# One projection stream, tiled weights, reordered seams and a GpSimd sum ahead of the ones pass in a hybrid decoder block

### What is the reference?

```python
mod = (c_act @ w_ada[l] + b_ada[l])[:, None, :]
shift1, scale1, gate1, shift2, scale2, gate2 = jnp.split(mod, N_MOD, axis=-1)
h = rmsnorm(x, g_norm_mix[l]) * (1.0 + scale1) + shift1
proj = h @ w_in[l]                          # (B,S,9728)
q, k, v, cb, cc, cx, g_a, g_b = jnp.split(proj, split_pts, axis=-1)
# 12 heads of 128 in 3 groups with (window, dilation) = (128,1), (512,4), (2048,16)
...
p = jnp.exp(scores - m)
denom = jnp.sum(p, axis=-1, keepdims=True)  # over the previous and the current block of 128 keys
o = jnp.einsum('brnhqk,brnkhe->brnqhe', p, vw.astype(jnp.float32))
...
y_attn = o_attn.reshape(B, S, ATTN_OUT_WIDTH).astype(x.dtype) @ w_branch_attn[l]
u = causal_short_conv(cc * cx, conv_w[l])
y_conv = (cb * u) @ w_branch_conv[l]
merged = jax.nn.sigmoid(g_a + ba) * y_attn + jax.nn.sigmoid(g_b + bb) * y_conv
x = x + gate1 * (merged @ w_out[l])
h2 = rmsnorm(x, g_norm_mlp[l]) * (1.0 + scale2) + shift2
x = x + gate2 * (jnp.square(jax.nn.relu(h2 @ w_mlp_in[l])) @ w_mlp_out[l])
return rmsnorm(x, g_norm_final)
```

### What was edited?

- The q/k projection units of all heads form one stream, one unit a pair, 18 units ahead of the pair (`LEAD`); the convolution's 24 units follow in the last 18 pairs.
- Where a pair has a previous and a current key block for both query blocks (108 of 192 pairs), GpSimd adds the two blocks' probabilities into a bf16 tile `PS`, and TensorE takes one pass of 256 columns through the ones, not two.
- GpSimd's modulation sums are dealt out at two operations a pair.
- All weights are laid out on the host in the order of their tiles, and each tile is loaded by one or two DMAs, not three or four; `w_ada` has a fourth buffer at the start, in halves.
- Seams: gates 0 and 1 of the first tile do both sigmoid products before the branch products; w1 and w2 tiles are requested and summed at other places; ScalarE copies the first MLP product one step earlier; in the first group of the last product, the products that need no VectorE sum come first where possible.

```diff
+LEAD = 18
...
         for gp in range(192):
...
-            for n in self.units(hi, pm):
-                if hi < 11:
-                    self.pe_proj(E, hi + 1, n)
-                else:
-                    self.pe_conv(E, 0, n, self.fill)
+            if gp + LEAD < 192:
+                self.pe_proj(E, *divmod(gp + LEAD, 16))
+            for n in self.conv_units(gp):
+                self.pe_conv(E, 0, n, self.fill)
             self.pe_pv(E, gp)
...
-        for f in range(8):
+        for f in range(2):
+            self.pe_sigmoids(E, 0, f)
+        for f in range(2):
+            self.pe_branches(E, 0, f)
+        for f in range(2, 8):
             self.pe_gate(E, 0, f)
...
         if not s0:
-            E.matmul(pb[:, 256:512], lhsT=self.onesb, rhs=pt4[:, :, 0, :], start=True, stop=False)
-            mm = E.matmul(pb[:, 256:512], lhsT=self.onesb, rhs=pt4[:, :, 1, :], start=False, stop=True)
+            E.wait_ge(self.sem('ps'), self.sums(gp + 1))
+            mm = E.matmul(pb[:, 256:512], lhsT=self.onesb, rhs=self.PS[gp % 3], start=True, stop=True)
...
+    def conv_units(self, gp):
+
+        n, c = LEAD, gp - 192 + LEAD
+        return range((c * 24 + n - 1) // n, ((c + 1) * 24 + n - 1) // n) if c >= 0 else ()
...
+        products = [('P1', 0, fl[:, :, ta], 'a', 0), ('P6', 4, s2, 'x', 3), ('P2', 1, fh[:, :, ta], 'a', 0),
+                    ('P7', 5, s3, 'x', 0), ('P5', 2, s1, 'y', 0), ('P4', 6, fh[:, :, tb], 'x', 0), ('P3', 3, s4, 'y', 4)]
+        if g == 0:
+            products[1:3] = products[2:0:-1]
...
+        if n == 0:
+            self.act_p1(E, 0)
         for m, (name, at) in enumerate((('P2', None), ('P5', 2), ('P4', 0), ('P3', 1))):
+            if m == 3 and n < 31:
+                self.act_p1(E, n + 1)
...
-                if G == 3 and i:
-                    for q in ((), (0,), (1,), (2, 3), (4,), (5,), (6,), (7,))[i]:
+                if G == 3:
+                    for q in ((), (), (0,), (1,), (2, 3), (4,), (5,), (6,))[i]:
                         self.dve_w2(E, q)
-        self.dve_f_sums(E, 0)
+                    if i == 5:
+                        self.dve_f_sums(E, 0)
+        self.dve_w2(E, 7)
         self.dve_w2(E, 8)
...
+            if hi < 4 and pm:
+                for i in range(30 * hi + 2 * pm - 2, 30 * hi + 2 * pm):
+                    self.pool_ada(E, *divmod(i, 15))
...
+            if not self.pair(gp)[2]:
+                pt4 = self.PT[gp % 3].rearrange('p (b t q) -> p b t q', b=2, t=2)
+                E.wait_ge(sem('pt'), gp + 1)
+                if gp >= 3:
+                    self.wait_full(E, ('pv', gp - 3))
+                E.tensor_tensor(out=self.PS[gp % 3], in0=pt4[:, :, 0, :], in1=pt4[:, :, 1, :], op=ALU.add).then_inc(sem('ps'), 1)
...
         p, n, _ = self.wtile[q]
-        w = self.io['w1'].rearrange('(k p) n -> p k n', p=128)
-        c0, c1, size = p * 128, (p + 16) * 128, n * 128
-        for at, k0, col in ((0, 0, c0), (3, 0, c1), (2, 4, c1), (1, 4, c0)):
-            E.dma_start(out=self.w1t[q][:, at], in_=w[:, k0:k0 + 4, col:col + size]).then_inc(self.sem('w1_%d' % q), 16)
+        E.dma_start(out=self.w1t[q][:, 0:4].rearrange('p q k n -> p (q k n)'),
+                    in_=self.io['w1'][:, p:p + n].rearrange('p j q k n -> p (j q k n)')).then_inc(self.sem('w1_%d' % q), 16)
...
         for p in range(j, j + n):
             self.wait_full(E, ('P3', 3, p))
-        w = self.io['w2'].rearrange('(j p) n -> p j n', p=128)
-        for at, j0, col in ((0, j, 0), (4, j, 512), (6, j + 16, 512), (2, j + 16, 0)):
-            E.dma_start(out=self.w2t[q][:, :, at, :], in_=w[:, j0:j0 + n, col:col + 512]).then_inc(self.sem('w2_%d' % q), 16)
+        for at in (0, 2):
+            E.dma_start(out=self.w2t[q][:, :, at:at + 2, :], in_=self.io['w2'][:, j:j + n, at:at + 2, :]
+                        ).then_inc(self.sem('w2_%d' % q), 16)
...
         for cg in range(4):
-            if cg == 3:
-                E.wait_ge(sem('adA'), 8)
-            E.dma_start(out=self.wst[cg % 3], in_=io['w_ada'][:, cg * 512:(cg + 1) * 512].rearrange('(k p) n -> p k n', p=128)
-                        ).then_inc(sem('wst%d' % (cg % 3)), 16)
+            for h in range(2):
+                E.dma_start(out=self.wst[cg][:, 4 * h:4 * h + 4, :], in_=io['w_ada'][cg][:, 4 * h:4 * h + 4, :]
+                            ).then_inc(sem('wst%d' % (2 * cg + h)), 16)
```

More of the change, by code:

```diff
@@ L52, in dram @@
         io = self.io = {}
[L53 to L56, removed]
+        for name, shape in (('x', [S, D]), ('ccol', [128, 8]), ('w_ada', [12, 128, 8, 512]), ('cols', [128, 48]),
+                            ('brow', [1, 2 * D]), ('gfin', [128, D]), ('wqk', [N_HEADS, 128, 8, 2, 128]),
+                            ('wv', [3, 128, 8, 512]), ('wcv', [2, 128, 3, 8, 512]), ('wg', [4, 128, 28, 256]), ('bgate', [128, 16]),
+                            ('convw', [128, 24]), ('w_out', [128, 8, D]), ('w1', [128, 16, 4, 4, 128]),
+                            ('w2', [128, 16, 4, 512]), ('abias', [N_HEADS, 128, 512]), ('ident', [128, 128])):
             io[name] = nc.dram_tensor(name, list(shape), F32, kind='ExternalInput').ap()
@@ L112, in sbuf @@
         self.PT = [bf16(188 + i, 512) for i in range(3)]
+        self.PS = [bf16(k, 256).rearrange('p (b q) -> p b q', b=2) for k in (191, 191.5, 206.5)]
         self.bias4 = [f32(192 + 2 * i, 512) for i in range(2)]
@@ L228, in pe @@
         self.turn = 0
-        for n in range(16):
-            self.pe_proj(E, 0, n)
+        for u in range(LEAD):
+            self.pe_proj(E, *divmod(u, 16))
         self.pe_scores(E, 0)
@@ L390, in pe_pv, with sums @@
         mm.then_inc(self.full[b], 1)
+    def sums(self, gp):
+        return sum(1 for i in range(gp) if not self.pair(i)[2])
     def pe_conv(self, E, t, n, bank):
@@ L405, in pe_gate, with pe_sigmoids, pe_branches @@
     def pe_gate(self, E, t, f):
[L406 to L409, removed]
+        self.pe_sigmoids(E, t, f)
+        self.pe_branches(E, t, f)
+    def pe_sigmoids(self, E, t, f):
+        (wb, wg), c = self.wgt[f // 2], slice(128 * (f % 2), 128 * (f % 2) + 128)
+        h = self.hc[t % 2]
+        if t == 0 and f % 2 == 0:
+            E.wait_ge(self.sem('wg%d' % (f // 2)), 32)
+        for m, name in ((0, 'ga'), (8, 'gb')):
             b = self.take(E, (name, t, f))
             for k in range(8):
-                mm = E.matmul(self.psf(b), lhsT=w[:, m + k, :], rhs=h[:, k, :], start=k == 0, stop=k == 7)
+                mm = E.matmul(self.psf(b), lhsT=wg[:, m + k, c], rhs=h[:, k, :], start=k == 0, stop=k == 7)
             mm.then_inc(self.full[b], 1)
+    def pe_branches(self, E, t, f):
+        (wb, wg), c = self.wgt[f // 2], slice(128 * (f % 2), 128 * (f % 2) + 128)
         b = self.take(E, ('yc', t, f))
@@ L417, in pe_gate @@
         for k in range(8):
-            mm = E.matmul(self.psf(b), lhsT=w[:, 4 + k, :], rhs=self.yT[:, k, :], start=k == 0, stop=k == 7)
+            mm = E.matmul(self.psf(b), lhsT=wb[:, 4 + k, c], rhs=self.yT[:, k, :], start=k == 0, stop=k == 7)
         mm.then_inc(self.full[b], 1)
@@ L423, in pe_gate @@
         for k in range(4):
-            mm = E.matmul(self.psf(b), lhsT=w[:, k, :], rhs=self.oTc[:, k, :], start=k == 0, stop=k == 3)
+            mm = E.matmul(self.psf(b), lhsT=wb[:, k, c], rhs=self.oTc[:, k, :], start=k == 0, stop=k == 3)
         mm.then_inc(self.full[b], 1)
@@ L479, in pe_mlp_out @@
         banks = {}
[L480 to L482 removed]
+        products = [('P1', 0, fl[:, :, ta], 'a', 0), ('P6', 4, s2, 'x', 3), ('P2', 1, fh[:, :, ta], 'a', 0),
+                    ('P7', 5, s3, 'x', 0), ('P5', 2, s1, 'y', 0), ('P4', 6, fh[:, :, tb], 'x', 0), ('P3', 3, s4, 'y', 4)]
+        if g == 0:
+            products[1:3] = products[2:0:-1]
+        for name, wi, rows, bank, count in products:
             if count:
@@ L490, in pe_mlp_out @@
                 if g == 0 and c == 0 and wi == 0:
-                    E.wait_ge(self.sem('w2_%d' % q), 64)
-                if g == 0 and c == 0 and wi == 1:
+                    E.wait_ge(self.sem('w2_%d' % q), 32)
+                if g == 0 and c == 0 and wi == 4:
                     E.wait_ge(self.sem('w2s'), 4 * q + 4)
@@ L521, in act @@
         self.act_bias(E, 0)
-        for n in range(16):
-            if n % 2 == 0:
-                self.act_proj(E, 0, n)
+        for u in range(0, LEAD, 2):
+            self.act_proj(E, *divmod(u, 16))
         for gp in range(192):
@@ L535, in act @@
                 self.act_ada(E, 2 * hi - 1)
[L536 to L540, removed]
+            u = gp + LEAD
+            if u < 192 and (g or u % 2 == 0):
+                self.act_proj(E, *divmod(u, 16))
+            for n in self.conv_units(gp):
+                self.act_conv(E, 0, n)
             if j and g == 0 and pm < 8:
@@ L793, in dve @@
                     self.dve_row(E, i)
-        for n in range(16):
-            if n % 2 == 1:
-                self.dve_proj(E, 0, n)
+        for u in range(1, LEAD, 2):
```

(74 more changed lines are left out.)

102 lines of the change are left out of this document (39 added, 63 removed).

### What does the profiler show before the change?

One profiled execution on the slowest core, in us unless ns is written; L12 is line 12 of the kernel. 1 busy time (PEld: TensorE's weight loads), 2 busy tenths in 40 slices (PEclk: granted clock), 3 DMA queues, 4 the chain that ended last, 5 costly groups with the idle time before them and its releaser, 6 DMA issues.

```text
span 2538.3 us, 36964 instructions; the slowest of 8 cores (2517.2 to 2538.3 us)
## 1 busy us (share of the span) xinstructions
PE 2325.1 (92%) x11720; PEld 1127.3 (44%) x11720; DVE 1353.7 (53%) x1925; ACT 811.1 (32%) x1408; POOL 730.9 (29%) x802
## 2 busy tenths in 40 slices
PE   2899989898987799999999999978999986999998
PEld 2455544454544344444444444433444432444443
DVE  3442345565655544535445354667677675565554
ACT  1552343445452313123132231334444431111111
POOL 0000175400001121121211212424455563544544
PEclk9999998999999999999999999989999998999999
DMA  9642845225219421121111210955323377445442
GB/s 245 163 166 75 249 125 163 79 47 109 57 40 154 107 64 67 75 76 67 42 67 76 75 67 26 164 121 135 129 75 122 95 162 179 166 166 182 175 174 99
DMA packets 185075, 293.49 MB, mean 116 GB/s; under 512 B 38324, under 2 KB 138420, under 8 KB 176824
## 3 DMA queue, kind: packets, MB, share of 16 engines
q1 hardware_dynamic: 109080, 246.04, 27.9%
q0 software_dynamic: 74080, 41.95, 13.2%
q10 hardware_dynamic: 1728, 3.15, 0.4%
HBM read 231.33 MB, written 101.71 MB: 131 GB/s over the span
## 4 chain that ended last, share of the span: by engine, by line
PE 76%; DMA 6%; DVE 5%; issue 4%; ACT 4%; POOL 2%; SPq 1%; DVEq 0%; ACTq 0%; POOLq 0%
PE ps L494 15%; PE ps L401 13%; PE ps L470 11%; PE ps L339 9%; PE ps L412 9%; PE ps L418 4%; PE ps L222 4%; PE ps L435 4%; DMA big<-w_ada 2%; PE ps L424 2%; DMA big<-w 2%; DMA big<-x 1%; DVE big L955 1%; SPq L1432 1%; POOL big L1274 1%
## 5 line engine op out<-in xcount | busy, mean ns | idle before, releaser
L470 PE MATMUL ps<-big 128*128 128x512 bf16 x1792 | 404.1, 389 | 45.1 <-DVE big L1108 35.2
L494 PE MATMUL ps<-big 128*128 128x512 bf16 x1792 | 390.2, 381 | 17.0 <-DMA big<-w 17.0
L339 PE MATMUL ps<-big 128*128 128x512 bf16 x1536 | 364.4, 385 | 0.0
L401 PE MATMUL ps<-big 128*128 128x512 bf16 x1536 | 337.9, 381 | 6.0 <-DMA big<-hTd 6.0
L470 PEld LDWEIGHTS ps<-big 128*128 128x128 bf16 x1792 | 177.8, 100 | 270.8 <-issue 72.0
L494 PEld LDWEIGHTS ps<-big 128*128 128x128 bf16 x1792 | 175.8, 98 | 231.1 <-issue 21.7
L1274 POOL TENSOR_TENSOR big<-big 128x512 bf16<-128x512 f32 x192 | 200.5, 1076 | 242.1 <-ACT big L755 241.9
L412 PE MATMUL ps<-big 128*128 128x512 bf16 x1024 | 233.6, 381 | 3.2 <-DVE big L1006 2.4
L401 PEld LDWEIGHTS ps<-big 128*128 128x128 bf16 x1536 | 150.1, 98 | 185.9 <-issue 9.8
L339 PEld LDWEIGHTS ps<-big 128*128 128x128 bf16 x1536 | 145.7, 99 | 155.0 <-issue 12.5
L969 DVE TENSOR_TENSOR big<-ps,big 128x512 f32<-128x512 f32 x128 | 137.9, 1077 | 119.3 <-PE ps L389 82.3
(11 more groups left out here) (149 smaller groups left out, 2913.3 us busy)
## 6 DMA issues: line engine op xcount, KB each, us to landing
big<-x SPq DMA_DIRECT2D x64, 512.0 KB, 6.5
fd<-big SPq DMA_DIRECT2D x128, 256.0 KB, 2.9
big<-fd SPq DMA_DIRECT2D x32, 1024.0 KB, 7.6
big<-w_ada SPq DMA_DIRECT2D x16, 1024.0 KB, 6.2
x1s<-big SPq DMA_DIRECT2D x32, 512.0 KB, 2.7
big<-x1s SPq DMA_DIRECT2D x32, 512.0 KB, 4.2
out<-big SPq DMA_DIRECT2D x32, 512.0 KB, 2.7
big<-w POOLq DMA_DIRECT2D x56, 256.0 KB, 8.9
```

What stands on the lines that cost most here:

```text
L339: mm = E.matmul(self.psf(b), lhsT=w[:, k, m, :], rhs=self.h_chunk(tc)[:, k, :], start=k == 0, stop=k == 7)
L401: mm = E.matmul(self.psf(b), lhsT=self.wc[c // 4][:, (1, 2, 0)[m], k, (c % 4) * 128:(c % 4) * 128 + 128], rhs=self.hc[t % 2][:, k, :], sta ...
L470: mm = E.matmul(self.psf(b), lhsT=self.w1t[q][:, wi, k, c * 128:(c + 1) * 128], rhs=h[hi][:, k, :], start=first and k == 0, stop=k == 3, s ...
L494: mm = E.matmul(self.psf(b), lhsT=rows[:, j, :], rhs=self.w2t[q][:, c, wi, :], start=first and j == 0, stop=j == 15, skip_group_check=True)
```

### How fast was the old version?

| | before |
|---|---|
| time, median of 3 runs | 2545.82 us |
| lowest run | 2542.09 us |
| profiled execution, its own time | 2539.94 us |
| its span (slowest core) | 2538.3 us |
| spans of the 8 cores | 2517.2 to 2538.3 us |
| TensorE busy | 2325.1 us (92%) |
| VectorE busy | 1353.7 us (53%) |
| ScalarE busy | 811.1 us (32%) |
| GpSimd busy | 730.9 us (29%) |
| mean granted TensorE clock of the slowest core | 0.975 |

### Did it help?

New time over old: 0.9859, so faster.

| | before | after |
|---|---|---|
| median of the runs in this comparison | 2543.95 us (4 runs) | 2535.17 us (4 runs) |
| lowest run | 2540.78 us | 2504.45 us |
| ratio after / before | | 0.9859, 95% interval 0.9836 to 0.9882 |
| profiled execution, its own time | 2539.94 us | 2509.65 us |
| its span | 2538.3 us | 2508.1 us |

The change makes the kernel 1.4% faster, about 36 us; the forecast was 128 us. The medians hold two executions of after (2850.03 and 2560.69 us) in which one die ran at a lower granted clock (0.83 and 0.95) and one of before (2937.76 us) far above the rest, and the ratio leaves these out.

What follows compares the result with a forecast made beforehand. TensorE was taken to bound the kernel, busy 2325 of 2538 us; attention 52, MLP 45, start 12, seam 10 and clock 12 sum to 131 us, taken as 128, giving 2418 us, between 2380 and 2460 us.

Steps and rivals of the forecast that it cites:

- 52 were forecast: In attention: the waits for exponents, the ones passes and GpSimd's trailing together were to win 52 us.
- the exponents' 55.9 us fit the head ends: In attention: 35 TensorE waits fit each head's last two pairs, without projection unit; one unit a pair removes about 50 us.
- Ones passes +12: In attention: dropping 108 second passes through ones, 256 columns each, saves TensorE 12 us.
- GpSimd -10: In attention: GpSimd, with modulation sums and new adds, trails TensorE in heads 0, 1 and 3, costing 10 us.
- MLP, 45 us from late tiles: In the MLP: waits of 45.1 and 17.0 us, mostly behind late weight tiles and VectorE sums; about 45 us goes.
- Start, 12 us: At the start: larger packets and a fourth buffer save about 12 of the 25.7 us wait for modulation sums.
- Seam, 10 us: At the seam: its wait of 6.1 us and the neighbouring waits give 10 us.
- Clock, 12 us: Over the kernel: filled pauses give back about 12 us of clock; L470 matmuls take 389 ns against 381.
- The way to a slower end, adds that come late in all pairs: In attention: GpSimd's add late in all 108 pairs, 2 us each, about 2700 us; slower by over 2% had chance 0.02.

### Why was the prediction wrong?

The forecast was 2418 us; the kernel runs 1.4% faster than before, not 5%. By stages of the slowest core, attention gave 25 us where 52 were forecast, the MLP lost 8 where 45 were to be won, the start gave 3 of 12 and the seam and the tiles behind it 9 of 10.

**Main cause.** The gain is the even stream of projections, and it is small because most of the waits that the forecast counted as gone come from a ring of two engines' queues and from VectorE's queue, which the change leaves alone. With the projections dealt by head again, all else kept, the kernel took 2558.31 us, 0.35% slower than before: with GpSimd's adds in place, the whole gain hangs on the stream. With one thing more moved, the denominators' logarithm and exponent one slice earlier, attention fell from 566.2 to 530.4 us and the kernel to 0.9703 of before.

**The step that failed first: the exponents' 55.9 us fit the head ends, and one unit a pair takes about 50 of them away.** They fell to 33.5 us, and with GpSimd's adds taken out they were 45.3 us: one unit a pair took away 10.6. Of the old waits some 35 us were in the first halves of heads 3, 6 and 9, where bias, exponent, logarithm, exponent, merge product and copy form a ring through ScalarE's and VectorE's queues that turns once in 4.0 us, while TensorE needs 2.2 us a pair. With the head ends that lie beside them TensorE waited 36.6 us there before and 35.9 after, for exponents and adds together. A total of 35 waits with a longest of 2.8 us does not say where they are; the waits stretch by stretch would have.

**Ones passes +12, GpSimd -10.** The passes were taken at 12 us, but putting them back raised TensorE's busy time in attention by only 5.9 us (513.03 against 507.15). That GpSimd would trail in heads 0, 1 and 3 for the amount of its work was the wrong cause: 12.0 of the 24.2 us went in one wait in head 0, where GpSimd's adds stood behind modulation sums that waited for `w_ada`, 1.5 us in all in the rest of the first three heads, and most of the remainder in the merge pairs, 0.3 to 0.5 us at a time. With the two passes put back attention is 5.8 us shorter, so the pair of terms is -6, not +2.

**MLP, 45 us from late tiles.** This step failed wholly, and it is the largest miss: TensorE's idle in the two products was 62.1 us before and is 64.6 us now. Late tiles were there: in the last 150 us of the first product VectorE waited 12.9 us for them before, and not at all now. But TensorE's waits behind VectorE did not fall with them, 10.8 us before and 13.1 after in the last 80 us. They are for VectorE's first sum of a step, which stands behind operand sums and behind ScalarE. With most of the w2 sums left out and every load in place, the waits in the last 97 us of that product fell from 13.1 to 7.1 us and the stage by 7 to 10 us. The last w2 tile still costs 12.7 us at the seam: it is asked for at about 2093 us, when the last w1 tile in its place is used up, and TensorE stands until 2106 us. And the large w1 loads slowed the transfers beside them: with w1 loaded as before, h2 landed in 10.7 us, not 17.8, though the product gained only 1 to 2 us by it (453.4 us on the mean of the eight cores, where the kernels with the large loads took 454.3 to 455.8).

**Start, 12 us.** The weights for the modulation landed at about 46 us in place of 56, and the wait for the modulation sums fell from 25.7 to 19.4 us, but the values were done only 3 us sooner (5 on the mean of the cores). The rows of x then became the chain; the chain of waits of after shows them:

```profile
10.12 36.04 DMA big<-w_ada
...
60.69 13.17 DMA big<-x
...
84.43 8.16 DMA big<-x
...
105.66 8.20 DMA big<-x
...
124.98 8.55 DMA big<-x
```

This was read from the traces and not tried.

**Seam, 10 us.** Right in size: the wait for the attention output fell from 6.1 to 1.7 us, and that of 6.0 us for the convolution's first input went, which is 10.4 us. The second lay in the last head, so it is counted in attention's 25 us.

**Clock, 12 us.** About half of it came: with the two passes put back, the same 11720 matmuls kept TensorE busy for 2319.7 us against 2325.1 before, 5.4 us less for clock and pauses together. From 340 to 430 us the granted clock rose from 0.91 to 1.00, but the first MLP product lost some (392 ns a matmul against 389), and the slowest core's mean is 0.977 against 0.975. The Trainium skill, "TensorE: Matmul & The Clock Gate", section "What's actually happening", says that an idle TensorE falls back to half its clock and a busy one gets it back; the runs agree in head 3: 0.94 in the merge pairs with their pauses, 1.00 in the same stretch once they were filled. Not every pause cost clock: in the merge pairs of head 9, with pauses of at most 1.5 us where head 3 had 2.3, it was 1.00.

**The way to a slower end, adds that come late in all pairs.** It did not happen with the stream: an add takes 0.67 us and is mostly hidden. Without the stream it came closer, with 34.7 us of waits for the adds and a kernel 0.35% slower than before.

### What carries over to other kernels?

Before a wait is counted as gone, look at the stretches in which it lies, and follow one period of the chain there: where it runs through two in-order queues and back, taking one link a step ahead helped here, and swapping the order within a step only exchanged one wait for another (33.5 us for 33.4). An add moved to an idle engine pays only when there is cover between its input and its use; here it needed the even stream to be nearly free, and still did not pay. A tile that lands earlier helps only where the work queued in front of the awaited operation is short: here the tiles came in time, and the wait stayed. Large weight loads should be judged by what they do to the transfers that share the DMA engines with them, and that by what it costs the stage, here 1 to 2 us.

### What did the runs show of the hardware?

- GpSimd and VectorE slow each other where both run two-input operations. While VectorE made the 128x2048 sums, GpSimd's squares of 128x512 took 2.02 us in place of 1.03, and VectorE's sums 1.88 us where the same sums took 1.23 at the start of the product, with GpSimd idle. GpSimd's squares in after (ns, least, median and most):

```profile
L1310 POOL TENSOR_TENSOR big<-big x192: 1029/1040/2022, 1657.1 to 2095.7; 128x512 bf16<-128x512 f32 x192
```

  One of 2.02 us starts at 1831.81 us and one at 1835.77 us. VectorE in the timeline, at the start of the product and in that stretch (start us, us, engine, line, op, out<-in):

```profile
1636.76 1.23 DVE L1085 TENSOR_TENSOR big<-big 128x2048 bf16<-128x2048 bf16 x1
...
1831.59 1.34 DVE L1083 TENSOR_TENSOR big<-big 128x2048 bf16<-128x2048 bf16 x1
1833.04 1.88 DVE L1085 TENSOR_TENSOR big<-big 128x2048 bf16<-128x2048 bf16 x1
1835.02 1.88 DVE L1087 TENSOR_TENSOR big<-big 128x2048 bf16<-128x2048 bf16 x1
```

  Behind these, TensorE stood for 3.6 us, until 1839.62 us. The Trainium skill, "GPSIMD Engine Reference", section "Key points", says that GpSimd shares its SBUF interfaces with VectorE and contends with VectorE's operations that have two SBUF inputs; the durations agree.
- Short pauses cost more than their length. In the merge pairs no wait was longer than 2.3 us, yet cutting the ring gained 35.8 us of attention for 29 us of waits (25.4 for the exponents, 3.6 for the adds); the other 7 us are TensorE's busy time, which fell from 507.15 to 500.49 us for the same 3038 matmuls. The granted clock was 0.98 in both, so the clock explains little of it. An estimate: a matmul of 512 columns lasts 381 ns where it adds 218 (390.8 us for 1792) to a dense stream, so after each pause some 0.16 us of it is not covered by its neighbours, and 33 waits fewer (54 and 21) make 5.4 of the 6.7 us.
